# Hyena / mLSTM step on one core: the last filter spectrum leaves the filter stage as raw parts, and VectorE scales the ninth token tile

## The chip, the core and the metric

The kernel runs on one core of a Trainium2 chip. The metric is the device time of one execution in microseconds (us). The engines are TensorE (PE, with PEld for its weight loads), VectorE (DVE), ScalarE (ACT), GpSimd (POOL) and SyncE (SP), which here only issues transfers.

## What is computed

The reference is one layer of a diffusion backbone over 1,024 sample tokens and 128 prompt tokens of 1,024 features. What matters for this change is its beginning:

```python
h = _rmsnorm(x, p['norm_mix_w']) * (1 + scale_m) + shift_m
proj = h @ p['w_in']
...
# in _hyena, on a third of proj:
k = _hyena_kernel(L, *p['hy_filt'])
n = 2 * L
y = jnp.fft.irfft(jnp.fft.rfft(v, n=n, axis=1) * jnp.fft.rfft(k, n=n, axis=0)[None], n=n, axis=1)[:, :L]
```

The filter `k` is made by a small network of positions. Its spectrum depends on no token, so the kernel makes it before it projects anything. After this part come the mLSTM scan, the output projection, and a feed-forward network with a 3x3 convolution, which take the larger part of the time.

## The kernel before

Each engine has its own list of instructions, written out by hand, and waits on semaphores. The program is a row of phases. At the end of a phase every engine meets at a barrier (`L259`), and POOL then clears the phase's semaphores one by one (`L262`, 75 of them for the phase named `kt`) before it does anything in the next phase. The other engines don't wait for that clearing.

**Phase `kt`** (`filter_and_spectra`) makes the filter and its spectrum. The spectrum comes in four units of 128 x 2,048 numbers (1 MB each), called kt 0 to 3. For each unit PE makes three groups of sums, ACT and DVE add and subtract them into `parts_of[n % 2]`, and four additions or subtractions, `butterflies`, turn the parts into the spectrum in `spec`. SP stores the spectrum to memory outside the core (`dram["kt"][n]`). POOL does the butterflies of units 0 to 2, DVE those of unit 3. `parts_of[1]` lies in `stage`, a buffer that the next phase needs as well. In the same phase ACT normalises the token tiles (`RowNorm`): of nine tiles of 128 tokens, three at a time (`L330`), it multiplies each by the inverse root of its mean square. The inverse is made by DVE (`L325`).

**Phase `proj`** (`project_and_hyena`) begins with 24 chunks of the normalised input: eight blocks of features by three groups of token tiles, the first eight chunks with tiles 0 to 2. For each, PE transposes the tiles into one of two banks (`L902`), DVE scales and shifts them into one of six slots (`L1225`; four of the slots lie in `stage`, two in `gates`), ACT rounds them into `h_hi` (`L1068`), and POOL or, for every third chunk, DVE takes the rest into `h_lo` (`L590`). PE's order is written out: transposes of chunks 0 to 7, then the first matrix products, each followed by the transposes of one more chunk:

```python
for n in range(KD):
    norm_chunk(n)
...
for i in range(3):
    for n in range(2):
        for k in range(KD):
            if n == 0:
                wait_lo(pe, KD * i + k)
            last = block_pieces(n, *weights(n), PIECES[i:i + 1], [k])
            if i == 0:
                norm_chunk(KD + KD * n + k)
```

`norm_chunk(n)` waits until chunk `n - 2` has left its bank. DVE's chunk `n` waits, from 6 on, until the `h_lo` of chunk `n - 6` is done. Then come 31 items of projection products, with the parts of the long convolution between them. At item 16 DVE multiplies the last quarter of the value's spectrum with kt 3 (`fold_products`, `L1255`), folds it (`fold_sums`), and only then does the two taps of item 17's short convolution (`L1433`, `L1435`). PE's item 19 may start when item 17's taps are done, since it writes the same banks (`wait_slot`).

## Time and profile before

| what | value |
|---|---|
| median of 3 runs | 1647.76 us (1645.88 to 1650.05) |
| the profiled execution, its own time | 1647.31 us |
| its span in the profile | 1645.3 us |
| mean granted TensorE clock | 0.98 of full speed |
| PE busy | 1560.6 us, 95% of the span |
| DVE busy | 984.5 us, 60% |
| ACT busy | 494.6 us, 30% |
| POOL busy | 482.9 us, 29% |

The span is what the hardware profiler recorded, from the first to the last instruction; the execution's own time has 2.0 us around it. A group of instructions is worth something only where PE, or what PE waits for, waits for it.

### The profile page before, as it was taken

To read this page: it belongs to the slowest core of one execution; us is meant where nothing else is said; L and a number is where in the kernel's file an instruction comes from. 1 tells how busy PE (TensorE), PEld (TensorE's weight loads), DVE (VectorE), ACT (ScalarE), POOL (GpSimd) and SP (SyncE) were. 2 spreads that over 40 slices of the span, in tenths; PEclk is the share of its full clock that TensorE was granted. 3 is DMA by queue.
4 is the path that set the end of the run, shared out by engine and by line. 5 is a ranking of instruction groups with operands and counts; after the bars stand their busy time and mean duration, and the time that the engine had idled before them with its cause. 6 is when DMAs were issued, how large, how long until landed. Compare 5 with 4: busy or idle time off the path is not lost.

```text
span 1645.3 us, 22934 instructions
## 1 busy us (share of the span) xinstructions
PE 1560.6 (95%) x9583; PEld 1434.6 (87%) x9583; DVE 984.5 (60%) x1368; ACT 494.6 (30%) x702; POOL 482.9 (29%) x217
## 2 busy tenths in 40 slices
PE   5889999999899979899899999999999999999996
PEld 1487799988899979799799999999999999999995
DVE  5656134767433437514888728854883787288835
ACT  2574112222333357542522212211221122022203
POOL 1655213322311169035332123221231221232210
PEclk9899999999999989999999999999999999999998
DMA  9752423443445496500010110110110101101102
GB/s 347 267 220 106 171 84 108 167 148 108 144 159 177 170 339 204 180 26 26 27 52 26 52 52 26 51 52 26 52 52 27 52 27 51 52 26 52 52 13 116
DMA packets 111193, 168.10 MB, mean 102 GB/s; under 512 B 6379, under 2 KB 88435, under 8 KB 105971
## 3 DMA queue, kind: packets, MB, share of 16 engines
q1 hardware_dynamic: 109039, 164.24, 28.8%
q10 hardware_dynamic: 2052, 2.40, 0.4%
q8 instruction: 76, 1.25, 0.3%
q14 instruction: 26, 0.21, 0.1%
HBM read 135.35 MB, written 31.27 MB: 101 GB/s over the span
## 4 chain that ended last, share of the span: by engine, by line
PE 56%; DVE 3%; ACT 1%; issue 0%; POOL 0%; ACTq 0%; DVEq 0%
PE psum L231 18%; PE psum L235 18%; PE psum L233 18%; DVE mlp_acc_a L3105 1%; DVE tail_scan_h L2985 1%; PE psum L3209 0%; PE psum L3369 0%; DVE mlp_h_lo L2991 0%; DVE w_raw L3174 0%; DVE mlp_h_lo L2979 0%; DVE mlp_acc_a L3174 0%; DVE tail_x L3129 0%; DVE mlp_h_lo L3036 0%; ACT tail_x L2882 0%; PE psum L3240 0%
## 5 line engine op out<-in xcount | busy, mean ns | idle before, releaser
L231 PE MATMUL psum<-mlp_h_hi,w_hi 128*128 128x384 f32 (+2 forms) x1248 | 304.5, 339 | 6.4 <-DVE mlp_acc_a L3105 3.5
L233 PE MATMUL psum<-mlp_h_lo,w_hi 128*128 128x384 f32 (+2 forms) x1248 | 301.0, 336 | 0.0
L235 PE MATMUL psum<-mlp_h_hi,w_lo 128*128 128x384 f32 (+2 forms) x1248 | 300.8, 336 | 0.0
L3105 DVE SCALAR_TENSOR_TENSOR w_raw<-psum,par,w_raw 128x945 f32<-128x945 f32 (+2 forms) x176 | 214.7, 1220 | 90.7 <-ACT w_raw L2926 87.0
L3105 DVE SCALAR_TENSOR_TENSOR mlp_acc_a<-psum,par,mlp_acc_a 128x945 f32<-128x945 f32 (+2 forms) x176 | 214.5, 1219 | 33.1 <-ACT mlp_acc_a L2926 29.9
L2697 POOL TENSOR_TENSOR w_lo<-w_raw,w_hi 128x2048 fp32r<-128x2048 f32 x32 | 148.1, 4627 | 288.4 <-ACT w_hi L2691 288.4
L231 PEld LDWEIGHTS psum<-mlp_h_hi,w_hi 128*128 128x128 f32 x1248 | 205.1, 189 | 25.7 <-issue 6.3
L233 PEld LDWEIGHTS psum<-mlp_h_lo,w_hi 128*128 128x128 f32 x1248 | 206.2, 189 | 15.3
L235 PEld LDWEIGHTS psum<-mlp_h_hi,w_lo 128*128 128x128 f32 x1248 | 205.9, 189 | 15.3
L3129 DVE SCALAR_TENSOR_TENSOR tail_x<-psum,mod,tail_x 128x384 f32<-128x384 f32 (+1 forms) x192 | 94.8, 515 | 128.4 <-PE psum L235 128.1
L231 PE MATMUL psum<-tail_g_hi,w_hi 128*128 128x384 f32 x480 | 160.3, 334 | 0.0
L233 PE MATMUL psum<-tail_g_lo,w_hi 128*128 128x384 f32 x480 | 160.3, 334 | 0.0
L235 PE MATMUL psum<-tail_g_hi,w_lo 128*128 128x384 f32 x480 | 160.3, 334 | 0.0
L231 PE MATMUL psum<-head_big_hi,w_hi 128*128 128x384 f32 (+3 forms) x578 | 146.6, 334 | 1.5 <-issue 1.2
L233 PE MATMUL psum<-head_big_lo,w_hi 128*128 128x384 f32 (+3 forms) x578 | 144.0, 330 | 0.0
L235 PE MATMUL psum<-head_big_hi,w_lo 128*128 128x384 f32 (+3 forms) x578 | 144.0, 330 | 0.0
L2800 POOL TENSOR_TENSOR tail_g_lo<-mlp_acc_a,tail_g_hi 128x1152 fp32r<-128x1152 f32 x20 | 53.8, 2691 | 249.4 <-ACT tail_g_hi L2939 249.4
L850 POOL TENSOR_TENSOR w_lo<-w_raw,w_hi 128x2048 fp32r<-128x2048 f32 (+1 forms) x13 | 60.7, 4669 | 202.3 <-ACT w_hi L1063 202.3
L231 PEld LDWEIGHTS psum<-head_big_hi,w_hi 128*128 128x128 f32 x578 | 97.9, 190 | 13.4 <-issue 6.9
L235 PEld LDWEIGHTS psum<-head_big_hi,w_lo 128*128 128x128 f32 x578 | 97.7, 190 | 7.2
L233 PEld LDWEIGHTS psum<-head_big_lo,w_hi 128*128 128x128 f32 x578 | 97.7, 190 | 7.1
L2691 ACT ACTIVATE w_hi<-w_raw 128x2048 fp32r<-128x2048 f32 x32 | 61.0, 1908 | 127.6 <-PE psum L235 127.6
(375 smaller groups left out, 2520.3 us busy)
## 6 DMA issues: line engine op xcount, KB each, us to landing
w_raw<-ffn_w_up SPq DMA_DIRECT2D x22, 1024.0 KB, 4.9
filt_ada<-ada_w SPq DMA_DIRECT2D x16, 1024.0 KB, 10.6
w_raw<-w_in SPq DMA_DIRECT2D x13, 1024.0 KB, 5.4
w_raw<-ffn_w_down SPq DMA_DIRECT2D x11, 1024.0 KB, 4.9
scan_rows_spread<-scratch_scan_rows SPq DMA_DIRECT2D x18, 512.0 KB, 5.5
rownorm_ada<-ada_w SPq DMA_DIRECT2D x8, 1024.0 KB, 7.7
rownorm_x<-x_sample SPq DMA_DIRECT2D x8, 512.0 KB, 5.3
scratch_kt<-kt_spec SPq DMA_DIRECT2D x4, 1024.0 KB, 3.8
```

The lines of the kernel that those rows point to most:

```text
L231: ins = nc.tensor.matmul(out, wh, x_hi(k, i), start=begin, stop=False)
L233: ins = nc.tensor.matmul(out, wh, x_lo(k, i), start=False, stop=False)
L235: ins = nc.tensor.matmul(out, wl, x_hi(k, i), start=False, stop=end)
L850: nc.gpsimd.tensor_tensor(weight_part("lo", u), raw(u), weight_part("hi", u).bitcast(F32), ALU.subtract)\
L2691: nc.scalar.activation(w_hi[:, u % 2, :], w_raw, ACT.Copy).then_inc(w_hi_done, 1)
L2697: nc.gpsimd.tensor_tensor(w_lo[:, u % 2, :], w_raw, w_hi[:, u % 2, :].bitcast(F32), ALU.subtract).then_inc(w_lo_done, 1)
L2800: nc.gpsimd.tensor_tensor(lo, acc_a[:, j, :], hi.bitcast(F32), ALU.subtract).then_inc(g_lo_done, 1)
L2985: ins = stt(out=hacc[:, c, h, :], in0=hacc[:, c, h, :], scalar=ss[:, c, h:h + 1], in1=o[:, h, chunk_at(t)], op0=ALU.mult, op1=ALU.mult)
L3105: ins = stt(out=out, in0=image(up_at)[:, r0 + dy:r1 + dy, c0 + dx:c1 + dx], scalar=weight(i, loc, t), in1=out, op0=ALU.mult, op1=ALU.add)
L3129: ins = stt(out=out, in0=src[:, a:z], scalar=gate[:, j:j + 1], in1=out, op0=ALU.mult, op1=ALU.add)
```

## The change

The butterflies of unit 3 leave the end of phase `kt`. SP stores the parts themselves, straight from `stage`, right behind unit 2's spectrum. In phase `proj`, DVE does the same four operations on them when it has loaded them back, ahead of the multiplications of item 16; the names of the two work buffers are swapped there for the last unit. Since the store now reads `stage`, DVE's first chunk in phase `proj` waits for the store to have ended (`spec_out[1]` at 32). And DVE, not ACT, scales the ninth token tile.

```diff
     def scale(self, act, g):
         act.wait_ge(self.rstds, g + 1)
-        for t in range(3 * g, 3 * g + 3):
+        for t in range(3 * g, min(3 * g + 3, NT - 1)):
             self.nc.scalar.activation(self.x[:, t, :], self.x[:, t, :], ACT.Copy, scale=self.rstd[:, t:t + 1])
+
+    def scale_last(self, dve):
+        dve.wait_ge(self.rstds, 3)
+        self.nc.vector.tensor_scalar_mul(self.x[:, NT - 1, :], self.x[:, NT - 1, :], self.rstd[:, NT - 1:NT])
...
             for n in range(CHUNKS):
                 g, k = n // KD, n % KD
+                if n == 0:
+                    dve.wait_ge(spec_out[1], 32)
                 dve.wait_ge(turned, n + 1)
...
                 butterflies(step, tt, x[:], t[:])
                 dve.wait_ge(k_in, 16 * (at_ + 2))
-                ka, kb, va, vb = ks[:, 0:4], ks[:, 4:8], x[:, 0:4], x[:, 4:8]
-                step.do(tt(t[:, 0:4], vb, kb, ALU.mult))
-                step.do(tt(t[:, 4:8], va, kb, ALU.mult))
+                kernel, spare = ks, t
+                if at_ == 3:
+                    butterflies(step, tt, t[:], ks[:])
+                    kernel, spare = t, ks
+                ka, kb, va, vb = kernel[:, 0:4], kernel[:, 4:8], x[:, 0:4], x[:, 4:8]
+                step.do(tt(spare[:, 0:4], vb, kb, ALU.mult))
+                step.do(tt(spare[:, 4:8], va, kb, ALU.mult))
...
-            sp.wait_ge(last_spec, 1)
-            sp.dma_start(dram["kt"][3], spec[:, 1]).then_inc(spec_out[1], 16)
+            sp.wait_ge(read, 12)
+            sp.dma_start(dram["kt"][3], parts_of[1][:]).then_inc(spec_out[1], 16)
...
-            dve.wait_ge(read, 12)
-            dve.wait_ge(spec_out[1], 16)
-            butterflies(step, tt, spec[:, 1], parts_of[1])
-            dve.sem_inc(last_spec, 1)
+            norm.scale_last(dve)
```

The first place is DVE's list around the end of phase `kt`. Before, from the last sums of unit 3 to the first chunk of phase `proj` (a row's number in front, the names are those of the section above):

```order
105 L2030 TENSOR_TENSOR head_stage<-psum,kt_third 128x2x256 [waits kt_odd_copied]
106 L1467 TENSOR_TENSOR kt_spec<-head_stage 128x2x256 [waits head_filter_spectrum_out1,kt_sums_read]
107 L1468 TENSOR_TENSOR kt_spec<-head_stage 128x2x256 [waits kt_dve_step]
108 L1469 TENSOR_TENSOR kt_spec<-head_stage 128x2x256 [waits kt_dve_step]
109 L1470 TENSOR_TENSOR kt_spec<-head_stage 128x2x256 [waits kt_dve_step]
110 L259 UNCONDITIONAL_BRANCH [waits kt_dve_step]
111 L1207 UNCONDITIONAL_BRANCH [waits barrier_Pool_Activation_PE_DVE_SP_release]
...
118 L1225 TENSOR_SCALAR head_stage<-psum,gain_mix,mod 128x384 [waits proj_chunk_transposed] x4
```

The same place now:

```order
105 L2039 TENSOR_TENSOR head_stage<-psum,kt_third 128x2x256 [waits kt_odd_copied]
106 L334 TENSOR_SCALAR rownorm_x<-rownorm_x,rownorm_rstd 128x1024 [waits kt_rstds]
107 L259 UNCONDITIONAL_BRANCH
108 L1211 UNCONDITIONAL_BRANCH [waits barrier_Pool_Activation_PE_DVE_SP_release]
...
115 L1231 TENSOR_SCALAR head_stage<-psum,gain_mix,mod 128x384 [waits proj_chunk_transposed,head_filter_spectrum_out1]
116 L1231 TENSOR_SCALAR head_stage<-psum,gain_mix,mod 128x384 [waits proj_chunk_transposed] x3
```

Four operations have gone and one has come, and the first chunk waits for the store (`head_filter_spectrum_out1`) besides its transposes.

The second place is DVE's list at item 16. Before, from the value's last butterfly to the end of the fold and the taps of item 17:

```order
248 L1470 TENSOR_TENSOR hyf_cross<-hyf_v_spectrum 128x2x256
249 L1264 TENSOR_TENSOR hyf_v_spectrum<-hyf_cross,hyf_k_spectrum 128x1024
...
260 L1282 TENSOR_TENSOR hyf_v_spectrum<-hyf_cross 128x512
261 L1433 SCALAR_TENSOR_TENSOR head_stage<-psum,par,head_stage 128x1154
262 L1435 SCALAR_TENSOR_TENSOR head_stage<-psum,par,head_stage 128x1154
```

The same place now:

```order
245 L1480 TENSOR_TENSOR hyf_cross<-hyf_v_spectrum 128x2x256
246 L1477 TENSOR_TENSOR hyf_v_spectrum<-hyf_k_spectrum 128x2x256
247 L1478 TENSOR_TENSOR hyf_v_spectrum<-hyf_k_spectrum 128x2x256
248 L1479 TENSOR_TENSOR hyf_v_spectrum<-hyf_k_spectrum 128x2x256
249 L1480 TENSOR_TENSOR hyf_v_spectrum<-hyf_k_spectrum 128x2x256
250 L1274 TENSOR_TENSOR hyf_k_spectrum<-hyf_cross,hyf_v_spectrum 128x1024
...
262 L1443 SCALAR_TENSOR_TENSOR head_stage<-psum,par,head_stage 128x1154
```

Four operations of 128 x 512 numbers stand ahead of the multiplications, and with them ahead of item 17's taps.

## Rows read from the trace of the kernel before

**Rows 1.** The page: busy time, share of the span and instructions.
```profile
PE 1560.6 (95%) x9583; PEld 1434.6 (87%) x9583; DVE 984.5 (60%) x1368; ACT 494.6 (30%) x702; POOL 482.9 (29%) x217
```

**Rows 2.** Timeline of all engines, 117 to 121.6 us: start, duration, engine, line.
```profile
116.38 3.23 ACT L330 ACTIVATE rownorm_x<-rownorm_x,rownorm_rstd 128x1024 f32<-128x1024 f32 x3 [0.30 <-DVE rownorm_rstd L325]
116.50 1.27 POOL L1470 TENSOR_TENSOR kt_spec<-kt_parts 128x512 f32<-128x512 f32 x1
116.95 1.36 DVE L1467 TENSOR_TENSOR kt_spec<-head_stage 128x512 f32<-128x512 f32 x1
117.84 0.32 SPq L1663 DMA_DIRECT2D scratch_kt<-kt_spec  x1
...
120.57 0.32 SPq L1665 DMA_DIRECT2D scratch_kt<-kt_spec  x1
...
121.45 0.45 PE L902 MATMUL psum<-ident,rownorm_x 128*128 128x128 f32 x1 [6.00 <-PEq L259]
```

**Rows 3.** Timeline of POOL, 104 to 140 us.
```profile
127.09 2.96 POOL L590 TENSOR_TENSOR head_big_lo<-head_stage,head_big_hi 128x384 fp32r<-128x384 f32 x3 [9.33 <-ACT head_big_hi L1068]
```

**Rows 4.** Timeline of DVE, 104 to 140 us.
```profile
122.36 1.32 DVE L1225 TENSOR_SCALAR head_stage<-psum,gain_mix,mod 128x384 f32<-128x384 f32 x2 [0.64 <-PE psum L902]
...
125.65 0.68 DVE L1225 TENSOR_SCALAR front_gates<-psum,gain_mix,mod 128x384 f32<-128x384 f32 x1 [0.30 <-PE psum L902]
...
126.70 0.67 DVE L1225 TENSOR_SCALAR front_gates<-psum,gain_mix,mod 128x384 f32<-128x384 f32 x1
128.22 0.68 DVE L1225 TENSOR_SCALAR head_stage<-psum,gain_mix,mod 128x384 f32<-128x384 f32 x1 [0.84 <-POOL head_big_lo L590]
129.19 0.68 DVE L1225 TENSOR_SCALAR head_stage<-psum,gain_mix,mod 128x384 f32<-128x384 f32 x1 [0.29 <-POOL head_big_lo L590]
```

**Rows 5.** Timeline of PE, 128 to 175 us: rows with idle time before them.
```profile
128.25 0.41 PE L231 MATMUL psum<-head_big_hi,w_hi 128*128 128x384 f32 x1 [0.27 <-POOL head_big_lo L590]
...
140.52 0.44 PE L902 MATMUL psum<-ident,rownorm_x 128*128 128x128 f32 x2 [0.51 <-DVE front_gates L1225]
```

**Rows 6.** The issue line of kt 3's store: time to landing.
```profile
DMA to landing us min/median/max: 3.8/3.8/3.8
```

**Rows 7.** Stretches: length, busy time by engine, PEclk, DMA share, GB/s.
```profile
118.50:121.25 2.75, 0.00 (x0) 0.00 (x0) 1.92 (x3) 1.10 (x2) 0.00 (x0) 0.52 0.91 381
121.25:124.00 2.75, 2.42 (x11) 1.91 (x11) 1.55 (x8) 0.81 (x2) 0.00 (x0) 0.50 0.92 384
122.00:122.25 0.25, 0.25 (x3) 0.25 (x2) 0.00 (x0) 0.00 (x0) 0.00 (x0) 0.50 1.24 524
126.50:133.50 7.00, 6.08 (x40) 4.90 (x41) 5.83 (x9) 3.86 (x7) 6.41 (x7) 1.00 0.99 419
```

**Rows 8.** Line 1298, the nearest VectorE operation to the tile's scaling.
```profile
L1298 DVE TENSOR_SCALAR hyi_value<-hyi_value,par x4: 808/820/822, 519.1 to 560.1; 128x1152 f32<-128x1152 f32 x4
```

**Rows 9.** Timelines of DVE and of POOL, 104 to 140 us.
```profile
106.88 0.78 DVE L315 TENSOR_SCALAR rownorm_mean_sq<-rownorm_sum_sq 128x3 f32<-128x3 f32 x1
...
106.34 1.29 POOL L1470 TENSOR_TENSOR kt_spec<-head_stage 128x512 f32<-128x512 f32 x1
```

**Rows 10.** Timeline of DVE, 365 to 480 us.
```profile
367.96 1.06 DVE L1467 TENSOR_TENSOR hyf_v_spectrum<-hyf_cross 128x512 f32<-128x512 f32 x1
...
402.60 0.69 DVE L1470 TENSOR_TENSOR hyf_cross<-hyf_v_spectrum 128x512 f32<-128x512 f32 x1
403.33 1.23 DVE L1264 TENSOR_TENSOR hyf_v_spectrum<-hyf_cross,hyf_k_spectrum 128x1024 f32<-128x1024 f32 x1
...
417.88 1.42 DVE L1435 SCALAR_TENSOR_TENSOR head_stage<-psum,par,head_stage 128x1154 f32<-128x1154 f32 x1
```

**Rows 11.** Timelines of PE, POOL and ACT: items 18 to 20.
```profile
422.53 0.69 PE L231 MATMUL psum<-head_big_hi,w_hi 128*128 128x384 f32 x3
...
422.50 4.90 POOL L850 TENSOR_TENSOR w_lo<-w_raw,w_hi 128x2176 fp32r<-128x2176 f32 x1 [0.75 <-ACT w_hi L1063]
...
435.38 1.31 ACT L1189 ACTIVATE head_stage<-psum,par 128x1154 f32<-128x1154 f32 x1 [7.22 <-PE psum L235]
```

More of the change, by code:

```diff
@@ L1262, in fold_products @@
                 dve.wait_ge(k_in, 16 * (at_ + 2))
-                ka, kb, va, vb = ks[:, 0:4], ks[:, 4:8], x[:, 0:4], x[:, 4:8]
-                step.do(tt(t[:, 0:4], vb, kb, ALU.mult))
-                step.do(tt(t[:, 4:8], va, kb, ALU.mult))
+                kernel, spare = ks, t
[5 more added lines that the diff above has]
+                step.do(tt(spare[:, 4:8], va, kb, ALU.mult))
                 step.do(tt(va, va, ka, ALU.mult))
                 step.do(tt(vb, vb, ka, ALU.mult))
-                step.do(tt(t[:, 0:4], va, t[:, 0:4], ALU.subtract))
-                step.do(tt(t[:, 4:8], vb, t[:, 4:8], ALU.add))
-                first, second = t[:, 0:8:2], t[:, 1:8:2]
+                step.do(tt(spare[:, 0:4], va, spare[:, 0:4], ALU.subtract))
+                step.do(tt(spare[:, 4:8], vb, spare[:, 4:8], ALU.add))
+                first, second = spare[:, 0:8:2], spare[:, 1:8:2]
                 step.do(tt(x[:, 0:4], first, second, ALU.add))
@@ L1553, in filter_and_spectra @@
         spec_done = ph.sem("spectrum_done")
-        last_spec = ph.sem("last_spectrum_done")
         prompt_read = ph.sem("prompt_read")
```

## The prediction

> **What bounds the kernel now.** I read the page first: PE is busy 95% of the span [rows 1], so a change elsewhere matters only where PE waits. Then I read the timeline of all engines around the end of phase `kt`, since four DVE operations are taken away there. PE stands still from 115.4 us to 121.45 us, 6.00 us, and what releases it is the barrier at L259 [rows 2]. That gap is what the change can shorten. What arrives last at the barrier? ACT's three tile scalings begin at 116.38 and take 3.23 us, to 119.61. POOL ends at 116.50 + 1.27 = 117.77. DVE's butterflies begin at 116.95, and SP can issue the store of kt 3 behind them only at 120.57, to 120.89. SP is last. PE starts 121.45 - 120.89 = 0.56 us behind it [rows 2].
>
> What follows the barrier needs more reading, because being earlier there isn't yet being earlier at PE's first product. POOL's first row of phase `proj` starts at 127.09, though the chunk that it names as its releaser had been rounded over 3 us before [rows 3]. Between the barrier and this row stand the 75 semaphore clears: 127.09 - 121.45 = 5.64 us. DVE starts its first chunk at 122.36 and its sixth (chunk 5) at 126.70. It waits for POOL's first two remainders before chunks 6 and 7, which start at 128.22 and 129.19 [rows 4]. PE's first product, at 128.25, waits for POOL's first remainder as well. Behind it PE still waits now and then for DVE's chunks, last for 0.51 us at 140.52 [rows 5]. From 129.19 DVE is the pace of this part: in 126.5 to 133.5 it is busy 5.83 of 7.00 us, including its waits for POOL at the start [rows 7]. After 140.52 PE waits for none of them. So the question of the first place is: when does DVE start chunk 7 after the change?
>
> **The end of phase `kt`.** Removed are four DVE operations: 120.57 - 116.95 = 3.6 us in front of SP's issue. Now DVE scales one tile. The nearest row is a scaling of 128x1152 numbers by a column, 0.82 us [rows 8], or 0.73 us for 1,024. It can start at 116.95, while POOL is inside its last operation, which ends at 117.77. A DVE operation on three columns, started at 106.88 beside such a POOL operation, took 0.78 us and ended at 107.66, just behind POOL's end at 107.63 [rows 9]. So I let the scaling wait for POOL: 117.77 + 0.73 = 118.50. ACT's two tiles end at 116.38 + 2/3 x 3.23 = 118.53. SP issues kt 2 at 117.84 as now and kt 3 about 0.35 us later, done at 118.5. All three arrive together, and the barrier opens at 118.53 + 0.56 = 119.1, 2.35 us earlier. If the scaling didn't wait for POOL, ACT and SP would still be there at 118.5, so its price is nothing, up to 118.5. The Trainium skill, page "SBUF — State Buffer", section "Who interferes with whom", states that such a DVE operation and a GpSimd operation exclude each other for the whole instruction, by issue order. By that rule and this order the sum is the same. With DVE first, POOL's last operation and both stores would come some 0.7 us later, but POOL's started at 116.50, 0.45 us ahead.
>
> POOL gets through its clears (one fewer) by 119.1 + 5.6 = 124.7 instead of 127.09.
>
> **The new wait.** DVE's first chunk may start only when the store of kt 3 has landed. Behind it on DVE stand all 24 chunks, and PE's transposes from chunk 2 on wait for those. The store is issued at about 118.2 instead of 120.57, but right behind kt 2's. Alone, kt 3 took 3.8 us to land [rows 6], at 124.4. Do two stores in a row overlap? The stretch 118.50 to 121.25 moved 2.75 us x 381 GB/s = 1.05 MB, which is kt 2 whole, and the next one 384 GB/s x 2.75 us, kt 3 whole [rows 7]. So the engines are busy moving one store for most of its time, and the second must follow. With work queued up, as in 126.5 to 133.5, they moved 419 GB/s [rows 7]: 2.10 MB take 5.0 us, from 118.5 to 123.5. From the end of a store's bytes (by 124.0) to its landing (124.4) it is 0.4 to 0.6 us, so kt 3 lands at 124.0, and DVE starts at **124.1**. The ends: at the 524 GB/s of the best quarter microsecond, 4.0 us, it would start at 123.1; one store strictly after the other, 117.84 + 2 x 3.8, at 125.5. I take 124.1 because queued transfers reach the middle rate for 7 us, and the peak only for moments. The Trainium skill, page "DMA: Bandwidth & Descriptors", section "Anatomy of one DMA", gives about 2.0 us plus the bytes at 436 GB/s. For the pair this makes 6.8 us from 117.84, landing at 124.6, an estimate; for one store it gives 4.4 us, where the trace has 3.8.
>
> So DVE starts 124.1 - 122.36 = 1.7 us later than now, though the barrier opens 2.35 us earlier. How much of it is left at chunk 7? Chunks 0 to 5 keep their rhythm, which PE's transposes set: chunk 5 started 126.70 - 122.36 = 4.34 us behind chunk 0. Chunk 6 then needn't wait for POOL (its first remainder comes about 2.4 us behind DVE's start) and starts at +5.0. Chunk 7 needs PE's transposes, which wait for chunk 5 to leave: +5.75. Now chunk 7 starts 129.19 - 122.36 = 6.83 us behind chunk 0. So 1.1 us of the delay are won back, and chunk 7 starts at 124.1 + 5.75 = 129.85, **0.65 us later**. TensorE's clock is granted at half in 121.25 to 124.00 and full in 126.5 to 133.5 [rows 7], having risen under the transposes. With PE still until 124.8 it may rise later, and the last of the eight transposes cost some 0.15 us more. PE's first product starts at about 129.7, 1.45 us later, but PE had waits for DVE behind it, so it falls back to DVE's delay by 140 us: **+0.8 us** in sum. By the ends of the landing it is -0.2 to +2.2 us.
>
> **Item 16.** Four operations of 128x512 are added. Their nearest rows follow each other at 403.33 - 402.60 = 0.73 us; one takes 1.06 us where POOL is busy [rows 10], which it isn't here. That is 2.9 us, up to 3.3. The operand was loaded long before. Item 17's taps end at 417.88 + 1.42 = 419.30, now at 422.2. PE's item 19, which waits for them, starts at 422.53 [rows 11]. That is a cover of 0.3 us over these 2.9. ACT's later steps and POOL's weight split, at 422.50 and 4.90 us long, move back by 2.9 as well, to 430.3, but item 20 needs them only when item 19 is over, at 435.38 [rows 11]. Unit 3's store of the product and the loads behind it on SP's queue move back too, and nothing wants them before 440 us. I take nothing, at most 0.4 us.
>
> **The sum** is 1647.31 + 0.8 = 1648.1 us for the execution that was profiled. It lay 0.45 us under the median of the runs, so the forecast is 1648.5 us.
>
> **The rivals.**
> *The barrier's gain comes through (chance 0.07).* DVE would have to start at 120.0, behind the transposes, and POOL's clears would then set the start: 2.35 us earlier, 1645.4 us. For it speaks the earlier barrier; against it the bytes of two stores, which can't move in 1.5 us. A landing at 123.4 makes no difference at all.
> *No difference, within 0.3 us of before (0.13).* It comes with stores faster than the middle rate, 1647.8 us.
> *The landing is late, 125.4 or more (0.12).* The two stores don't overlap: +2.0 us, 1649.8 us.
> *Item 16 isn't covered (0.10), the case on the slower side.* Place: PE's start of item 19. It decides from 0.3 us of cover on. Should PE reach item 19 at once and DVE come later by all of its four operations, it costs 2.6 us, and with the 0.8 above it is 1651.2 us.
> *My forecast, +0.3 to +1.4 us (0.58):* 1648.1 to 1649.2 us.
>
> **How the numbers follow.** About 0.3%, 4.9 us, is what a measurement of this kernel can tell from no change. None of these cases reaches it alone. The runs of before themselves lie between 1645.88 and 1650.05, so a couple of microseconds come on top of any case. Slower by over 0.3% needs a DVE start after 128 us, or two of the cases with a slow draw: 0.05. Faster by as much has no mechanism here: 0.03. Within: 0.92. The range is 1645 to 1651.5 us: from the gain's case to item 16 uncovered.
>
> **What would show it.** The barrier opens about 2.3 us earlier, near 119.1. The DVE tile scaling ends near 118.5, behind POOL's last operation. DVE's first chunk names the landing of kt 3's store as its releaser, near 124, and PE stands still between two transposes for about 4 us. POOL's first remainder no longer waits for clears. Chunk 7 starts near 129.9. At item 19 PE doesn't wait for DVE. I would be wrong if the store landed by 122, if DVE's chunks weren't the pace after 130, or if PE waited at item 19.

## The result, and the profile after

| | before | changed |
|---|---|---|
| median of 18 runs each | 1647.69 us (1645.16 to 1652.37) | 1651.11 us (1648.24 to 1653.38) |
| ratio, 95% interval | | 1.0021 [1.0013, 1.0028] |
| span of the profiled execution, its own time | 1645.3, 1647.31 us | 1647.2, 1649.3 us |

The change costs about 3.4 us (2.1 to 4.6). It is inside the 0.3% called "within", and 1651.11 lies inside the forecast's range, near its upper end. But the forecast was +0.8 us, and its own band of +0.3 to +1.4 us missed it: the interval leaves no change out.

The page of the changed kernel answers to [rows 1]. DVE has one instruction more (four moved and one scaling added), ACT one less, and the sums of busy time hardly differ:

```profile
PE 1558.3 (95%) x9583; PEld 1435.8 (87%) x9583; DVE 989.0 (60%) x1369; ACT 493.5 (30%) x701; POOL 484.9 (29%) x217
```

A page can't show three microseconds. I compare the two timelines at the place. For that they need a common zero: the execution profiled after reached phase `kt`'s end 1.64 us earlier, by start-up alone (POOL's last butterfly ended at 114.86 + 1.27 = 116.13 there, and at 117.77 before [rows 2]). **All marks below are counted from the end of POOL's last butterfly.** The change doesn't touch that operation.

The timeline of SP, 104 to 200 us, in the changed kernel. L1672 issues kt 2's store (with the one before it in one row), L1674 kt 3's; the third row holds two `w_in` loads, of which the second is issued only at its end, and the last one three loads of `ada_w`:

```profile
106.08 10.45 SPq L1672 DMA_DIRECT2D scratch_kt<-kt_spec  x2
116.58 0.43 SPq L1674 DMA_DIRECT2D scratch_kt<-head_stage  x1
...
147.83 21.82 SPq L803 DMA_DIRECT2D w_raw<-w_in  x2
169.70 1.77 SPq L660 DMA_DIRECT2D rownorm_ada<-ada_w  x3
```

And the issue line L1674, which answers to [rows 6]:

```profile
DMA to landing us min/median/max: 6.2/6.2/6.2
```

The store of kt 3 is issued at +0.45 and lands 6.2 us later, where it took 3.8 us alone. The timeline of DVE, 116 to 131 us, answers to [rows 4]:

```profile
115.17 1.51 DVE L334 TENSOR_SCALAR rownorm_x<-rownorm_x,rownorm_rstd 128x1024 f32<-128x1024 f32 x1
...
122.85 1.26 DVE L1231 TENSOR_SCALAR head_stage<-psum,gain_mix,mod 128x384 f32<-128x384 f32 x2 [5.01 <-DMA scratch_kt<-head_stage]
124.52 1.32 DVE L1231 TENSOR_SCALAR head_stage<-psum,gain_mix,mod 128x384 f32<-128x384 f32 x2 [0.41 <-PE psum L906]
126.19 0.68 DVE L1231 TENSOR_SCALAR front_gates<-psum,gain_mix,mod 128x384 f32<-128x384 f32 x1 [0.36 <-PE psum L906]
126.79 1.10 DVE L594 TENSOR_TENSOR head_big_lo<-head_stage,head_big_hi 128x384 fp32r<-128x384 f32 x1
127.81 0.67 DVE L1231 TENSOR_SCALAR front_gates<-psum,gain_mix,mod 128x384 f32<-128x384 f32 x1
128.39 1.40 DVE L1231 TENSOR_SCALAR head_stage<-psum,gain_mix,mod 128x384 f32<-128x384 f32 x2
...
132.73 1.71 DVE L594 TENSOR_TENSOR head_big_lo<-head_stage,head_big_hi 128x512 fp32r<-128x512 f32 x1
134.36 0.80 DVE L1231 TENSOR_SCALAR front_gates<-psum,gain_mix,mod 128x512 f32<-128x512 f32 x1
```

DVE stands still for 5.01 us with the landing as its releaser: the new wait. The timeline of PE, 117 to 130 us (the answer to [rows 5] and to the last row of [rows 2]):

```profile
117.56 1.51 PE L906 MATMUL psum<-ident,rownorm_x 128*128 128x128 f32 x6 [3.78 <-PEq L259]
123.58 4.02 PE L906 MATMUL psum<-ident,rownorm_x 128*128 128x128 f32 x15 [4.51 <-DVE head_stage L1231]
128.53 0.55 PE L906 MATMUL psum<-ident,rownorm_x 128*128 128x128 f32 x3 [0.93 <-DVE front_gates L1231]
128.83 0.42 PE L231 MATMUL psum<-head_big_hi,w_hi 128*128 128x384 f32 x1
```

The barrier's gap fell from 6.00 to 3.78 us, and 4.51 us of waiting for DVE came in behind it. PE's first product starts at +12.70, where it was +10.48: 2.2 us later.

The marks of both kernels, each from a row's start:

| from POOL's last butterfly | before | changed | difference |
|---|---|---|---|
| PE's first transpose (barrier) | 3.68 | 1.43 | -2.25 |
| DVE's chunk 0 | 4.59 | 6.72 | +2.13 |
| PE's first product | 10.48 | 12.70 | +2.22 |
| SP's first `w_in` load of unit 1, called "the load at 147" | 29.44 | 31.70 | +2.26 |
| ACT's read of a product, called "the mark at 195" | 77.23 | 81.10 | +3.87 |
| end of span | 1527.56 | 1531.11 | +3.55 |

So the loss that this trace shows has two parts: 2.2 us at the first product, and 1.6 us between the load at 147 and the mark at 195. The second is seen in PE's stretches. Of the changed kernel: length, busy time with instructions of PE, PEld, DVE, ACT and POOL, granted clock, DMA share, GB/s:

```profile
180.00:182.00 2.00, 0.60 (x8) 0.11 (x8) 1.19 (x1) 0.00 (x0) 0.00 (x0) 0.96 1.05 430
182.00:184.00 2.00, 2.00 (x10) 0.55 (x3) 0.00 (x0) 0.00 (x0) 0.00 (x0) 0.50 0.98 414
184.00:186.00 2.00, 2.00 (x10) 1.79 (x9) 0.00 (x0) 0.00 (x0) 0.00 (x0) 0.68 1.04 434
```

The same stretches of the kernel before:

```profile
180.00:182.00 2.00, 0.92 (x8) 0.11 (x8) 0.57 (x1) 0.00 (x0) 0.00 (x0) 1.00 1.05 426
182.00:184.00 2.00, 2.00 (x15) 1.81 (x12) 0.00 (x0) 0.00 (x0) 0.00 (x0) 1.00 0.97 410
184.00:186.00 2.00, 2.00 (x13) 1.82 (x12) 0.00 (x0) 0.00 (x0) 0.00 (x0) 1.00 0.96 397
```

After, the clock stands at 0.50 (1.2 of 2.4 GHz), and 10 matmuls start in 2 us instead of 15. What PE did ahead of that is nearly the same in both: short matmuls on `ada_w`, and two waits for its loads, 1.37 and 1.40 us long after, 1.35 and 1.40 before. Their rows, in the timeline of PE after:

```profile
179.27 1.04 PE L942 MATMUL psum<-rownorm_ada,par 128*2 128x512 f32 x8 [1.37 <-DMA rownorm_ada<-ada_w]
181.71 1.81 PE L942 MATMUL psum<-rownorm_ada,par 128*2 128x512 f32 x8 [1.40 <-DMA rownorm_ada<-ada_w]
```

and before:

```profile
178.64 1.04 PE L938 MATMUL psum<-rownorm_ada,par 128*2 128x512 f32 x8 [1.35 <-DMA rownorm_ada<-ada_w]
181.08 1.04 PE L938 MATMUL psum<-rownorm_ada,par 128*2 128x512 f32 x8 [1.40 <-DMA rownorm_ada<-ada_w]
```

The same eight matmuls took 1.81 us instead of 1.04.

**The theory, and the rivals.** Theory: DVE's wait for kt 3's landing ("landing" is the end of the store's transfer) makes the first product 2.2 us late, and the later start lets the clock fall behind the `ada_w` waits, for 1.6 us more. Rival A: the scaling on DVE costs it. Rival B: item 16's four operations aren't covered. Rival C: the earlier barrier itself harms, since PE's clock behind it is lower. The first four experiments undo one part each.

### The profile page after: what moved, and what is told of

It reads as the page before. It is cut to its first block, busy times and chain, and to the rows that moved or that the text cites. A ratio compares the mean times of both kernels' runs of the same rounds, so it can differ in the third digit from the quotient of the medians.

```text
span 1647.2 us, 22932 instructions
## 1 busy us (share of the span) xinstructions
PE 1558.3 (95%) x9583; PEld 1435.8 (87%) x9583; DVE 989.0 (60%) x1369; ACT 493.5 (30%) x701; POOL 484.9 (29%) x217
## 4 chain that ended last, share of the span: by engine, by line
PE 54%; DVE 4%; ACT 1%; issue 0%; POOL 0%; ACTq 0%; DVEq 0%
PE psum L231 18%; PE psum L233 18%; PE psum L235 18%; DVE w_raw L3111 1%; DVE mlp_acc_a L3111 1%; DVE tail_scan_h L2991 1%; PE psum L3215 0%; PE psum L3375 0%; DVE mlp_h_lo L2997 0%; DVE w_raw L3180 0%; DVE mlp_h_lo L2985 0%; ACT w_raw L2932 0%; DVE mlp_acc_a L3180 0%; DVE tail_x L3135 0%; DVE mlp_h_lo L3042 0%
```

## Experiments: the parts one by one

**e1_parts_in_spec.** kt 3's parts are put in the free spectrum buffer instead of the stage, so that no chunk waits for the store; ACT waits instead for kt 1's landing before it writes there. The four operations in item 16 and the scaling stay. The main places:

```
-                if n == 0:
-                    dve.wait_ge(spec_out[1], 32)
...
-        parts_of = [ph.sb("parts", [P, 8, HC2])[:], flat_stage[:, 0:8 * HC2].rearrange("p (a c) -> p a c", a=8)]
+        parts = ph.sb("parts", [P, 8, HC2])[:]
+        parts_of = [parts, flat_stage[:, 0:8 * HC2].rearrange("p (a c) -> p a c", a=8), parts, spec[:, 1]]
...
+                if g == 9:
+                    act.wait_ge(spec_out[1], 16)
```

> The changed kernel, but unit 3's parts are made in the second half of spec, whose last store (kt 1) landed before, and not in stage. DVE's first chunk then waits for no store; ACT waits for kt 1's landing before it writes there. Theory A (the new wait for the landing eats the barrier's gain and more): the barrier stays 2.3 us earlier than in the kernel before, DVE's first chunk follows it at once, PE's first product comes about 2.3 us earlier than before, and the time is 1645.4 us, 5 to 6 us under the changed kernel. Rival B (the four operations added at item 16 make the loss): the time stays 2 to 3 us above the kernel before, with a wait of PE at item 19. Rival C (the loss is a matter of TensorE's granted clock around 182 us and of nothing else): PE's first product is earlier, but the time is within 1 us of the changed kernel.

Measured: 1646.35 us beside 1646.67, ratio 1.0002 [0.9991, 1.0013]. The barrier opens at +1.42, DVE starts at +2.10, and the first product at +8.17, 2.3 us earlier than before. That is the gain the barrier promised. But at the load at 147 only 0.80 us of it is left. The stretches of e1, in the columns as above:

```profile
122.00:124.00 2.00, 1.02 (x7) 0.61 (x6) 0.96 (x3) 0.68 (x2) 1.44 (x2) 1.00 0.40 74
124.00:126.00 2.00, 2.00 (x9) 1.79 (x8) 1.71 (x4) 1.05 (x2) 2.00 (x3) 0.52 0.95 385
126.00:128.00 2.00, 2.00 (x11) 1.87 (x11) 1.22 (x2) 0.63 (x1) 2.00 (x3) 0.63 1.00 418
```

The clock is at half while the first products run, about 3.4 us of them (124.1 to 127.5), which takes the other 1.5 us. What follows: the landing wait is worth 4.5 us at the first product (12.70 against 8.17), and without it the change isn't slower. Rivals A and B fall for this kernel, as both parts are still in it. It isn't faster either. At this place the clock is the likely reason; e6 below tests that.

**e2_parts_only.** The changed kernel with the ninth tile left to ACT.

```
-        for t in range(3 * g, min(3 * g + 3, NT - 1)):
+        for t in range(3 * g, 3 * g + 3):
...
-            norm.scale_last(dve)
```

> The changed kernel with all nine token tiles scaled by ACT. Theory A: the barrier opens 1.1 us later (ACT ends at 119.6 instead of 118.5), but DVE's first chunk waits for the landing of kt 3 in both, so the time is that of the changed kernel within 0.5 us. Rival (DVE's tile scaling itself costs or gains something on the path): 1 us or more either way.

Measured: 1650.11 us beside 1646.67, ratio 1.0026 [1.0016, 1.0035]. The barrier opens 0.6 us later (+2.02; 1.1 us were expected), and everything from DVE's chunk 0 on (+6.73) to the mark at 195 (81.10) is as in the changed kernel. So the scaling brings nothing as long as the landing is what DVE waits for, and the loss is that of the parts alone.

**e3_scale_only.** The kernel before with the ninth tile scaled by DVE, behind its four butterflies.

```
             dve.sem_inc(last_spec, 1)
+            norm.scale_last(dve)
```

> The kernel before with only the ninth tile moved: DVE scales it behind its four butterflies, and the last spectrum is stored as before. DVE then ends 0.75 us behind its last butterfly, that is 0.35 us behind SP's last issue, so the barrier opens 0.3 to 0.4 us later than before: 1648.1 us. A loss of over 1 us would say that the scaling holds up something else.

Measured: 1647.35 us beside 1646.67, ratio 1.0010 [0.9999, 1.0021]. Barrier +0.24, first product +0.25, span +0.3 by the marks; the interval of the times holds 1.0. Rival A is worth 0.3 us, and only where DVE is last.

**e4_gates_first.** The changed kernel with chunks 0 and 1 written to other buffers, so that only chunk 2 must wait for the landing.

```
-    full = [flat_stage[:, 512 * i:512 * i + 512] for i in range(4)] + [mem["gates"][:, 512 * i:512 * i + 512] for i in range(2)]
+    full = [mem["gates"][:, 512 * i:512 * i + 512] for i in range(2)] + [flat_stage[:, 512 * i:512 * i + 512] for i in range(4)]
...
-                if n == 0:
+                if n == 2:
                     dve.wait_ge(spec_out[1], 32)
```

> The changed kernel with the six slots of the chunks in another order: chunks 0 and 1 go to the two slots in gates, which nobody reads any more, and only chunk 2, the first in stage, waits for kt 3's landing. Theory A: DVE does chunks 0 and 1 while the store is under way, PE has chunks 2 and 3 transposed when it lands, and the wait costs 1.3 to 1.7 us less: 1649.5 us, still 1.5 to 2 us above the kernel before. If the landing weren't what binds, nothing changes. PE's clock may rise earlier too, since it stands still for less.

Measured: 1649.99 us beside 1646.67, ratio 1.0025 [1.0014, 1.0035]. The gain that was expected didn't come. The first product does start 1.2 us earlier than in the changed kernel (+11.53), but the load at 147 comes at +31.90, 0.2 us later than there. The wait has moved to chunk 2, as the row of DVE says:

```profile
122.42 1.26 DVE L1231 TENSOR_SCALAR head_stage<-psum,gain_mix,mod 128x384 f32<-128x384 f32 x2 [3.05 <-DMA scratch_kt<-head_stage]
```

This is +6.70 (122.42 - 115.72), where chunk 2 of the changed kernel starts at 124.52 - 116.13 = +8.39. So the chunks behind the wait are 1.7 us earlier at first, and chunk 7 still 1.1 us. Chunk 8 is 0.3 us earlier, and chunk 10 is 0.2 us late. In between DVE waits for PE, chunk 9 for instance, and PE is at half clock:

```profile
130.84 0.81 DVE L1231 TENSOR_SCALAR head_stage<-psum,gain_mix,mod 128x512 f32<-128x512 f32 x1 [0.58 <-PE psum L906]
```

and the stretch of e4 around it, in the columns as above:

```profile
128.00:130.00 2.00, 2.00 (x9) 1.90 (x9) 1.83 (x3) 0.52 (x1) 1.92 (x2) 0.50 0.99 418
```

The half clock lasted to 130.2, 14.5 us behind POOL's last butterfly, where it ended 11.1 us behind it in the changed kernel. That is 3.4 us more of it, while the first products ran. The gain was there and went to the clock. So this run shows that an earlier DVE and an earlier first product don't last when the clock is still low behind them; it says nothing against the theory's wait, and little for it.

## Experiments: when the store lands, and the cold clock

**e5_store_first.** Only the order of two issues on SP is changed: kt 3's store, which somebody waits for, ahead of kt 2's, which nobody waits for.

```
-            for n in range(3):
+            for n in (0, 1, 3, 2):
+                if n == 3:
+                    sp.wait_ge(read, 12)
+                    sp.dma_start(dram["kt"][3], parts_of[1][:]).then_inc(spec_out[1], 16)
+                    continue
```

> The changed kernel with two stores swapped on SP: the parts of unit 3 are ready 0.85 us before unit 2's spectrum, and are stored first. Nothing else differs, the new wait stands. Theory A' (the wait is long because kt 3's bytes queue behind kt 2's): alone in front, kt 3 lands 3.8 us behind its issue instead of 6.2, some 3.5 us earlier than in the changed kernel, DVE's first chunk starts within 1.5 us of the barrier, and the time falls to that of the run with the parts in spec, 3 us under the changed kernel, ratio 1.000 to the kernel before. Rival (two stores share the engines equally, whichever is first): it lands after 6 us again, about 1.2 us earlier than in the changed kernel, and the time falls by 1 us at most.

Measured: 1647.11 us beside 1648.15, ratio 0.9997 [0.9983, 1.0010]. The timeline of SP in e5 has kt 3's store at -0.83:

```profile
114.43 0.32 SPq L1673 DMA_DIRECT2D scratch_kt<-head_stage  x1
```

and its timeline of DVE the first chunk, and the remainder between chunks 4 and 5:

```profile
118.31 1.26 DVE L1231 TENSOR_SCALAR head_stage<-psum,gain_mix,mod 128x384 f32<-128x384 f32 x2 [1.70 <-DMA scratch_kt<-head_stage]
...
122.25 1.09 DVE L594 TENSOR_TENSOR head_big_lo<-head_stage,head_big_hi 128x384 fp32r<-128x384 f32 x1
```

In front, the store lands after 3.9 us. DVE waits 1.70 us instead of 5.01 and starts at +3.05, 3.7 us earlier than in the changed kernel: 1.3 us by the earlier issue (-0.83 against +0.45), the rest by the shorter way to the landing. Against the kernel before, the load at 147 is 1.85 us earlier and the mark at 195 is 1.72 us earlier. That kt 3's place behind kt 2's bytes set DVE's start is shown by this: one swap, no operation changed, and the loss is gone. Over the whole kernel its interval still holds 1.0; the span beyond 200 us gives back what the first marks gained (end of span 1527.54, before 1527.56).

**e6_warm.** e1 with 16 products in front of the barrier whose result nothing reads, so that PE isn't idle there.

```
+            pe.wait_ge(read, 10)
+            for i in range(16):
+                nc.tensor.matmul(ps[:, 0, :], halves(0)[0][:, 0, :], k_hi[:, 0, NT - 1, :], start=True, stop=True)
```

> The run with the parts in spec, with 16 more products of 512 columns on PE behind its last sums, written over a bank that is free and read by nobody, some 3.5 us of work where PE stood still for the barrier. Their results are not used. Theory D (the barrier's gain was lost again since TensorE's clock was granted at half during the first chunks): the clock stays full from 115 us on, PE's transposes and first products take their full-clock times, PE waits less behind its first product, and the time falls by 1 to 2 us against the run with the parts in spec, to 1645 us, ratio 0.999. Rival (POOL's clears and DVE's pace hold the stage whatever the clock): no difference from that run.

Measured: 1648.51 us beside 1648.15, ratio 1.0005 [0.9995, 1.0014]. The stretches of e6:

```profile
122.00:124.00 2.00, 0.82 (x6) 0.50 (x4) 0.59 (x1) 0.22 (x1) 1.69 (x2) 1.00 0.52 111
124.00:126.00 2.00, 2.00 (x16) 1.72 (x14) 1.71 (x4) 1.05 (x2) 2.00 (x3) 1.00 0.98 397
```

16 matmuls instead of e1's 9 in 124 to 126, at a granted clock of 1.00, and the load at 147 is at +27.18, 2.26 us earlier than before. Here then the whole gain of the barrier arrives. This answers rival C for e1: the half clock of the first products is worth 1.5 us (28.64 - 27.18), and it is gone when PE has work up to the barrier. The way from the idle time to that half clock isn't shown: in e1 the clock was back at 1.00 in 122 to 124, with PE busy for 1.02 of 2.00 us, and fell again behind it; in e6 PE is busy for 0.82 us there, and the clock stays. The time isn't lower for it, though: 1 to 2 us less than e1 were expected, and e6 stands at 1.0005, e1 at 1.0002. For 50 us later the clock falls, behind the `ada_w` waits, of which e6 has three:

```profile
173.01 1.04 PE L942 MATMUL psum<-rownorm_ada,par 128*2 128x512 f32 x8 [1.45 <-DMA rownorm_ada<-ada_w]
...
177.74 1.89 PE L942 MATMUL psum<-rownorm_ada,par 128*2 128x512 f32 x8 [1.41 <-DMA rownorm_ada<-ada_w]
```

1.89 us for the last eight instead of 1.04, and the mark at 195 stands at 77.79, 0.56 us later than before.

**e7_fold_twice and e8_after_again.** For rival B: the four operations of item 16 once more (they overwrite the same result), and beside it the changed kernel a second time. One run each.

```
                     butterflies(step, tt, t[:], ks[:])
+                    butterflies(step, tt, t[:], ks[:])
```

> The changed kernel with the four operations of item 16 done twice, with the same outcome: 2.9 us more on DVE ahead of item 17's taps. If the cover that I read is right, the changed kernel's taps end 0.3 to 0.5 us before PE wants them. Then PE waits 2.4 to 2.6 us for DVE at item 19, and item 18's center tap and the weight split move back by another 2.9 us. If PE doesn't wait, there was more cover than I read.

> The changed kernel once more, for a second trace. In the first trace TensorE's clock was granted at half around 182 to 185 us, where PE waits twice for ada_w's transfers, and 1.6 us were lost there against the kernel before. If that belongs to the kernel, it is here again; if it is a draw that differs between executions, it may be missing, while the delay of 2.2 us at the first product, counted from the end of POOL's last butterfly, must be here again.

Measured: 1655.33 and 1649.24 us. The second run of the changed kernel repeats each mark of the result's table within 0.02 us up to 195, the half clock near 182 too. With the doubled operations PE waits at item 19, where it doesn't in the changed kernel (timeline of PE, e7):

```profile
426.91 1.18 PE L231 MATMUL psum<-head_big_hi,w_hi 128*128 128x384 f32 x3 [2.46 <-DVE head_stage L1446]
```

The four take 2.91 us (403.62 to the fifth's 406.52 in e7), so the cover behind the change's own four is 2.91 - 2.46 = 0.45 us. Rival B is wrong, but close. The clock fell behind this wait too, as the stretches of e7 show:

```profile
424.00:427.00 3.00, 0.54 (x4) 0.22 (x2) 2.82 (x2) 0.11 (x1) 0.00 (x0) 1.00 0.85 306
427.00:430.00 3.00, 3.00 (x10) 2.72 (x11) 0.00 (x0) 3.00 (x3) 1.16 (x1) 0.52 0.75 262
```

At SP's load at 459 us (465.63 in e7, 461.36 in e8) e7 is 4.3 us behind e8: the 2.46 of the wait and, an estimate, some 1.7 for half clock, 10 matmuls in 427 to 430 where e8 has 19. A wait of 2.5 us had cost 4.3, in one run each.

## Experiments: the waits at 180 us

**e9_ada_early and e10_ada_early_before.** What does the second part of the loss come from? PE waits there twice for `ada_w`, whose loads stand on SP's queue behind a `w_in` load that is held for 21.8 us until a buffer is free. In both kernels these three loads are issued ahead of it.

```
+                if n == 2:
+                    for k in ada_parts[3]:
+                        load_ada(k)
                 if n == first_item(u):
...
-                if n in (2, 3):
-                    for k in ada_parts[n + 1]:
+                if n == 3:
+                    for k in ada_parts[4]:
                         load_ada(k)
```

> The changed kernel with one piece of SP's queue moved: the loads 3 to 5 of ada_w are issued ahead of the load of w_in at item 2, which waits for POOL's split, and not behind it, so some 9 us earlier. In the changed kernel PE waits twice 1.4 us for them, and in four traces out of four with the wait for kt 3's landing the clock was then granted at half for the next stretch. If those waits make the drop, both go: 2.8 us of waits and 1.6 us of half clock, 4.4 us in all, to 1646.5 us, ratio 0.999. If the drop comes of something else (of where the execution stands when the clock is decided), 2.8 us go at most and the clock still falls near 182 us.

> The same move in the kernel before, where the waits are there but no drop of the clock near 182 us: 2.8 us fewer, 1645 us, ratio 0.998. The difference to the run before this one is what the change costs when no clock drop hangs on it: 2.2 us, since that much was lost by the first product. If it is 3.4 us or more, the clock near 182 us has no part in the loss.

Measured: e9 (on the changed kernel) 1648.34 us beside 1648.27, ratio 0.9991 [0.9979, 1.0004]; e10 (on the kernel before) 1644.3 us, ratio 0.9972 [0.9961, 0.9982]. In e9 the waits are gone. The same line in its timeline of PE:

```profile
176.15 2.76 PE L945 MATMUL psum<-rownorm_ada,par 128*2 128x512 f32 x24
```

and its stretches, in the columns as above:

```profile
176.00:178.00 2.00, 2.00 (x22) 0.54 (x24) 0.40 (x1) 1.31 (x1) 0.00 (x0) 1.00 0.00 0
178.00:180.00 2.00, 2.00 (x19) 1.07 (x7) 1.97 (x2) 0.00 (x0) 0.00 (x0) 1.00 0.86 238
```

All 24 matmuls in one row without idle time, and the clock stays at 1.00. At the mark at 195 e9 gains 81.10 - 76.35 = 4.75 us on the changed kernel, and e10 gains 77.23 - 74.16 = 3.07 on the kernel before. The difference, 1.68 us, is what the half clock cost the changed kernel alone. Of e9's 4.75 us 2.8 are left at the end of the span, of e10's 3.07 1.3. Between e9 and e10 2.19 us are left at this mark, the first product's delay and nothing more. The timed ratios differ by 0.0019, some 3.1 us, but each interval is 2 us wide to either side, so the times alone don't tell 2.2 from 3.4; the marks do, up to 200 us.

**e11_best and e12_warm_ada_early.** e11 is the changed kernel with e5's and e9's edits; e12 is e6 with e9's.

> The changed kernel with unit 3's parts stored ahead of unit 2's spectrum and with the early loads of ada_w: 1.7 us under the kernel before for the first, 2.8 us for the second, 4.5 us together, ratio 0.9973, faster than the kernel before and than all the others but perhaps the next. If the gain of the first is eaten by the clock later on, it is the 2.8 us alone.

> The run with parts in spec and 16 more products on PE whose results are unused, now with the early loads of ada_w. Without them it was 2.3 us ahead of the kernel before at the first w_in load of the projection, and lost 2.8 us around 177 us, where the clock fell. If the waits for ada_w made that drop, the 2.3 us are kept and 2.8 us of waits saved: 5 us under the kernel before, ratio 0.997. If the clock falls near 177 us all the same, 2 to 3 us of it are lost again.

Measured: e11 1644.86 us, ratio 0.9978 [0.9966, 0.9990]; e12 1644.14 us, ratio 0.9975 [0.9963, 0.9987], both beside 1648.27. They are faster than both kernels, and so is e10, which holds nothing of the change (0.9972). For e11 4.5 us under the kernel before were expected and 3.4 came, for e12 5 and 4.1. The three can't be told apart: at the mark at 195 e11 and e12 are 1.9 and 2.3 us ahead of e10, but whatever the store in parts gains at the barrier isn't seen in the time.

The marks of the runs together (from the end of POOL's last butterfly, in us):

| | barrier | DVE chunk 0 | first product | load at 147 | mark at 195 | end |
|---|---|---|---|---|---|---|
| before | 3.68 | 4.59 | 10.48 | 29.44 | 77.23 | 1527.56 |
| changed | 1.43 | 6.72 | 12.70 | 31.70 | 81.10 | 1531.11 |
| e1 | 1.42 | 2.10 | 8.17 | 28.64 | 76.46 | 1530.86 |
| e3 | 3.92 | 4.84 | 10.73 | 29.70 | 77.70 | 1527.88 |
| e4 | 1.42 | 2.34 | 11.53 | 31.90 | 81.25 | 1531.81 |
| e5 | 1.08 | 3.05 | 9.03 | 27.59 | 75.51 | 1527.54 |
| e6 | 1.50 | 2.06 | 8.21 | 27.18 | 77.79 | 1530.03 |
| e9 | 1.42 | 6.70 | 12.68 | 31.67 | 76.35 | 1528.33 |
| e10 | 3.68 | 4.60 | 10.49 | 29.45 | 74.16 | 1526.23 |
| e11 | 1.05 | 3.05 | 9.01 | 27.56 | 72.22 | 1527.39 |
| e12 | 1.51 | 2.07 | 8.23 | 27.18 | 71.90 | 1524.97 |

## Why the prediction was right, and where it was off

**The barrier: right.** It was to open 2.35 us earlier, by 0.56 us behind three works that end together. It opened 2.25 us earlier, 0.55 us behind SP's issue of kt 3's store (116.58 + 0.43 = 117.01), which took 0.1 us longer than forecast. DVE's scaling ended 0.55 us behind POOL's last operation (115.17 + 1.51 = 116.68, against 116.13), where the forecast let it wait for POOL and then take 0.73. Its row lasts 1.51 us, twice the 0.73 that its size suggests: it began beside POOL's operation.

**The landing: right in kind, 0.4 us off.** The sum had DVE start at 124.1 in the time of the trace before; it started at 122.85 + 1.64 = 124.49. The bytes of the two stores did queue, and the second took 6.2 us from its issue. The middle rate of 419 GB/s was a little too good for two stores in a row: the changed kernel's stretches 116.75 to 118.75 and 118.75 to 120.75 moved 393 and 406 GB/s. The Trainium skill, page "DMA: Bandwidth & Descriptors", section "Anatomy of one DMA", would have given 124.6 for the landing, an estimate; measured 116.58 + 6.2 + 1.64 = 124.4. The page states its fit for transfers that GpSimd issues, and these are issued by SP: it comes near for the pair, and for one store it is 0.6 us too long (4.4 against 3.8).

**The step that failed: "So 1.1 us of the delay are won back", the rhythm of the chunks behind DVE's start.** The forecast let chunk 5 follow 4.34 us behind chunk 0, as before, chunk 7 at +5.75, and the first product 1.45 us later than before, of which 0.8 would stay. Measured: chunk 5 at 127.81 - 122.85 = 4.96, chunk 7 at about +6.2 (the second half of the row at 128.39), the first product 2.22 us later, and at 147 us still 2.26. What stood in between is a DVE operation that the forecast took over at its old length. The remainder between chunks 4 and 5 took 1.10 us at 126.79. In the kernel before it is the first of these rows, of its timeline of DVE; the others are the remainder of chunk 8 and chunk 11:

```profile
126.24 0.55 DVE L590 TENSOR_TENSOR head_big_lo<-head_stage,head_big_hi 128x384 fp32r<-128x384 f32 x1
...
132.67 1.16 DVE L590 TENSOR_TENSOR head_big_lo<-head_stage,head_big_hi 128x512 fp32r<-128x512 f32 x1
133.75 0.80 DVE L1225 TENSOR_SCALAR front_gates<-psum,gain_mix,mod 128x512 f32<-128x512 f32 x1
```

Before, POOL was still at its clears then and had nothing running. After, its remainders had begun, as POOL's timeline shows:

```profile
124.16 1.98 POOL L594 TENSOR_TENSOR head_big_lo<-head_stage,head_big_hi 128x384 fp32r<-128x384 f32 x2 [8.02 <-ACT head_big_hi L1072]
126.47 1.00 POOL L594 TENSOR_TENSOR head_big_lo<-head_stage,head_big_hi 128x384 fp32r<-128x384 f32 x1 [0.33 <-ACT head_big_hi L1072]
127.50 1.24 POOL L594 TENSOR_TENSOR head_big_lo<-front_gates,head_big_hi 128x384 fp32r<-128x384 f32 x1
```

POOL's 126.47 + 1.00 ends at 127.47, and DVE's operation, 0.55 us of work where nothing runs beside it, ends at 127.89, 0.42 behind it. So it was held for most of POOL's operation. The Trainium skill, page "SBUF — State Buffer", section "Who interferes with whom", states beside the rule that the forecast named that an operation with two inputs in SBUF contends with GpSimd's reads; the trace agrees here, with 0.55 against 1.10 us. The remainder of chunk 8 ran beside POOL's in both kernels, but met it differently: 1.71 us at 132.73, 1.16 before. I had thought of POOL for the scaling and not for these: POOL free of its clears was counted as a help for chunk 6 and not as a burden for DVE's own remainders.

Along DVE's list the delay against the kernel before is 2.13 us at chunk 0 and 1.56 at chunk 7, where 0.65 were forecast: 0.4 more by the landing, 0.5 by the rhythm. It is 1.70 at chunk 10 and 2.25 at chunk 11 (134.36 - 116.13 against 133.75 - 117.77), right behind the remainder of chunk 8, and stays there. That the two remainders make up the most of it is read from rows and wasn't tried by an experiment of its own. e5 fits it (1.09 us for the same operation, beside POOL's 121.92 to 125.18), and so does e1, where POOL is still at its clears and it takes 0.55.

**The step that was missing: the clock at 182 us, 1.6 to 1.7 us.** The forecast looked at the clock behind the barrier alone. The waits for `ada_w` were in the trace before, 1.35 and 1.40 us with a granted clock of 1.00 behind them, and nothing was forecast to come of them. In all five traces that start their products late (the changed one in both its traces, e2, e4, e7) the half clock stands behind them. It is absent before, in e1, e3 and e5, and gone in e9, whose start is just as late but whose waits are away. So it takes the waits, and something besides that all late starts had and most early ones hadn't; the runs don't tell what. Lateness isn't the condition: e6 is early and has it too, behind three waits and not two. The traces are one execution each, two for the changed kernel, but the clocks of all executions on record point the same way: the mean granted clock is 0.9791 in the 34 executions of the kernel before that were timed beside e2 and e4, 0.9769 in e2's twelve and 0.9767 in e4's eleven. The 0.0022 of 1,650 us are some 7 us more of half clock, an estimate, and the changed kernel's trace has two such stretches more: 3.5 us behind the barrier, where PE mostly waits, and 3.4 us at 182.

**Item 16: right.** A cover of 0.45 us behind the four operations (0.3 forecast), no wait at item 19, and the works behind moved by up to 2.9 us without any effect: in the changed kernel the taps end at 423.05 + 1.42 = 424.47, and item 20 starts in its rhythm.

**The sum.** +2.26 (forecast 0.8) and +1.6 (forecast 0) make +3.87 at the mark at 195 and +3.55 at the end of the span; timed +3.4 (2.1 to 4.6). The forecast of no change that can be told held because the two together stay under 4.9 us: by the width of that band, and not because the sum was right. Both misses went the same way; the median lies 0.4 us inside the upper end of the range. Of the rivals "item 16 isn't covered" has nearly the measured time, 1651.2 us, but that is luck: its wait isn't in the trace. "The landing is late" is nearest in kind, at +2.0 us (the ends of the sum make it +2.2), but the landing was 0.4 us late and not 1.4.

**Open.** Which stretches of an execution get the half clock beyond 200 us. e1 and e5 are 0.8 and 1.7 us ahead of the kernel before at 195, and 3.3 us behind and level at the end of the span; their half clock stretches at 355 to 363, 444 to 455 and 574 to 592 us are longer in sum. The waits that they stand behind were there before as well. No run here tells why the same waits bring 3.4 us of half clock in one kernel, 6.8 in another and none in a third. e9 lacks the half clock at 182, but the mean granted clock of its twelve executions is 0.9776, not above the 0.9786 of the kernel before beside it: what it saves there seems to come back in part later.

## What to carry to other kernels

A buffer that is handed over by a store is free when its bytes have left, not when the store is issued: look at what is queued ahead of it, and issue first the store that somebody waits for (here 3.7 us of DVE's start, and the whole loss, for two issues swapped). Where a change frees an engine earlier, ask which operations of a neighbour now run beside it, and take their durations from rows in which the two overlap. A wait of PE of one or two microseconds can cost a further 1.7 us in clock behind it, and whether it does isn't seen from the wait. Moving three loads ahead of a blocked one on SP's queue took such waits away, and in the kernel before, where the clock stood at 1.00 with them and without, it was worth more (0.9972) than the 2.25 us that the change could have brought at its barrier.

## What the runs showed of the hardware that wasn't expected

- Two stores of 1 MB, issued 0.37 us apart on one queue, landed one behind the other: the second 6.2 us after its issue, one with nothing ahead of it after 3.8 to 3.9 us.
- Two waits of 1.4 us between short matmuls were followed by about 3.4 us of 1.2 GHz in five traces here (and three such waits in a sixth, e6), and by full clock in four with the same two waits. It cost 1.6 to 1.7 us where it came. In e7 a wait of 2.46 us was followed by the same.
- A VectorE subtraction with two inputs in SBUF took 0.55 us with GpSimd idle and 1.10 us beside a GpSimd operation that had begun 0.3 us earlier.
- 16 products that nobody reads, run in PE's idle time, kept the clock at 2.4 GHz for the first products and gained 1.5 us at the load at 147.
- Two executions of the changed kernel repeat their marks within 0.02 us up to the one at 195; at the end of the span they are 0.4 us apart. The start-up differs by up to 2.5 us between the traces.
